# Final RMSNorm of a two-block transformer: row transposes inside the last down projection, norm applied per token

### Which function is being tuned?

```python
def rmsnorm(x, w):
    x32 = x.astype(jnp.float32)
    y = x32 * lax.rsqrt(jnp.mean(x32 * x32, axis=-1, keepdims=True) + EPS)
    return (y * w.astype(jnp.float32)).astype(x.dtype)
...
    ff = (jax.nn.silu(u @ w_ffn_gate[l]) * (u @ w_ffn_up[l])) @ w_ffn_down[l]     # 2816 -> 1024
    h = h + g2 * ff
return rmsnorm(h, final_norm_w)          # (1, 512, 1024)
```

### What was edited?

Each finished tile of `h` is multiplied by the norm's gain alone (`gain_h`, on ScalarE) and turned into rows by four transposes, which TensorE runs after the next tile's first unit; PSUM banks 2 to 5 hold one block of 128 tokens each. After four tiles ScalarE copies the first halves of the rows to `rows`. The sums of squares are taken per token on partitions, by matmuls with one column of `ones` on the free side: one set for the first seven tiles (`sqsum`) ahead of the last unit, one for the eighth straight from its squares. The root is taken on a [128, 4] tile. At the end ScalarE scales the first half of each row block in place and VectorE the second half out of PSUM, with one value per partition.

```diff
--- before.py
+++ after.py
@@ -135,6 +135,9 @@
         sq = [tmp[3], tmp[4]]
         region = top[0]
 
+        rows = place("rows", [P, NB, D], F32, base + 16 * KIB)
+        gain_h = place("gain_h", [P, KT, S], F32, base + 32 * KIB)
+        last_var, last_log, last_root, last_rstd = (small[:, 34 + 4 * n:38 + 4 * n] for n in range(4))
         csil, lbound, gap = small[:, 0:8], small[:, 8:12], small[:, 12:16]
         neglam, subln8 = small[:, 16:17], small[:, 17:18]
         scale1, scale2 = small[:, 18:26], small[:, 26:34]
@@ -361,8 +364,9 @@
         x_in = sem("x_in")
         in_t = sem("in_t")
         out_in = sem("out_in")
-        fin_t = sem("fin_t")
-        fin_c = sem("fin_c")
+        f_ready, f_turned, f_moved = sem("f_ready"), sem("f_turned"), sem("f_moved")
+        f_sum, f_rstd, f_root = sem("f_sum"), sem("f_rstd"), sem("f_root")
+        f_late, f_early = sem("f_late"), sem("f_early")
 
         class Residual:
 
@@ -408,7 +412,7 @@
             dve.scalar_tensor_tensor(xl[:, m], h[:, m], column(gain, m), xh[:, m].bitcast(F32),
                                      ALU.mult, ALU.subtract).then_inc(r.x_lo.sem, 1)
 
-        def pool_squares(pool, r, prior, ada=None):
+        def pool_squares(pool, r, prior, ada=None, tiles=KT):
 
             def load_ada(start, stop):
                 for n in range(24 * ada + start, 24 * ada + min(stop, 24)):
@@ -422,7 +426,7 @@
             if prior is not None:
                 wait(pool, prior.total, 1)
             pool.memset(sqsum[:, :], 0.0).then_inc(r.added.sem, 1)
-            for m in range(KT):
+            for m in range(tiles):
                 if ada is not None:
 
                     load_ada(3 * m + 2, 3 * m + 5)
@@ -1039,8 +1043,9 @@
             load_units(sp, at1)
 
             for b in range(NB):
-                sp.wait_ge(fin_c, 2 * (b + 1))
-                sp.dma_start(out[0, b * P:(b + 1) * P, :], xin[:, b, :]).then_inc(out_in, 16)
+                sp.wait_ge(f_early, b + 1)
+                sp.wait_ge(f_late, b + 1)
+                sp.dma_start(out[0, b * P:(b + 1) * P, :], rows[:, b, :]).then_inc(out_in, 16)
             sp.wait_ge(out_in, 16 * NB)
 
         @block.gpsimd
@@ -1105,7 +1110,7 @@
             pool.dma_start(alibi[:, :, :], a["alibi"]).then_inc(at2.loaded, 16)
             normed(pool, U["diff"], lambda t: soft_pool(pool, at2, dprob, t), nothing, nothing, nothing, HG)
             pool_squares(pool, r2a, rx)
-            pool_squares(pool, r2f, r2a)
+            pool_squares(pool, r2f, r2a, tiles=KT - 1)
 
 
         @block.scalar
@@ -1272,7 +1277,29 @@
             modulate_act(act, "2", 24)
             ffn_act(act, U["gu2"], f2)
             act.preload_act_table_set(EXP_LN)
-            res_act(act, U["down2"], r2f, None)
+            u = U["down2"]
+            for n in range(u.count * u.body):
+                t, j = n // u.body, n % u.body
+                split_hi(act, u, ahead(u, t, j, t == u.count - 1))
+                if j % 3 == 2:
+                    m = n // 3
+                    if m >= 2:
+                        wait(act, r2f.added, m)
+                    wait(act, r2f.h_new, m + 1)
+                    residual_sq(act, r2f, m, m % 2)
+                    act.activation(gain_h[:, m], h[:, m], ACT.Copy, scale=column("final2", m)).then_inc(f_ready, 1)
+                    if m == 4:
+                        act.wait_ge(f_turned, 4)
+                        for b in range(NB):
+                            act.activation(rows[:, b, 0:S], ps[:, 2 + b], ACT.Copy).then_inc(f_moved, 1)
+            act.wait_ge(f_rstd, 1)
+            act.activation(last_log, last_var, ACT.Ln).then_inc(f_root, 1)
+            act.wait_ge(f_root, 1)
+            act.activation(last_root, last_log, ACT.Exp, scale=-0.5).then_inc(f_root, 1)
+            act.wait_ge(f_rstd, 4)
+            act.wait_ge(f_moved, NB)
+            for b in range(NB):
+                act.activation(rows[:, b, 0:S], rows[:, b, 0:S], ACT.Copy, scale=last_rstd[:, b:b + 1]).then_inc(f_early, 1)
 
         @block.vector
         def _(dve):
@@ -1593,15 +1620,20 @@
             wait(dve, r2a.rstd, 4)
             modulate_dve(dve, "2", scale2, 24)
             ffn_dve(dve, U["gu2"], f2, scaled=False)
-            res_dve(dve, U["down2"], r2f, None, modulation=40)
-            wait(dve, r2f.rstd, 4)
-            for m in range(KT):
-                dve.scalar_tensor_tensor(h[:, m], h[:, m], column("final2", m), rstd[:, :], ALU.mult, ALU.mult)\
-                   .then_inc(n_scaled["f"], 1)
+            res_dve(dve, U["down2"], r2f, None, modulation=40, refined=False)
+            dve.wait_ge(f_sum, 1)
+            dve.tensor_scalar(last_var, ps[:, 6, 0:NB], 1.0 / D, EPS, ALU.mult, ALU.add).then_inc(f_rstd, 1)
+            dve.wait_ge(f_root, 2)
+            dve.wait_ge(f_rstd, 1)
+            dve.tensor_tensor(last_var, last_var, last_root, ALU.mult).then_inc(f_rstd, 1)
+            dve.wait_ge(f_rstd, 2)
+            dve.scalar_tensor_tensor(last_var, last_var, -0.5, last_root, ALU.mult, ALU.mult).then_inc(f_rstd, 1)
+            dve.wait_ge(f_rstd, 3)
+            dve.scalar_tensor_tensor(last_rstd, last_var, 1.5, last_root, ALU.add, ALU.mult).then_inc(f_rstd, 1)
+            dve.wait_ge(f_rstd, 4)
+            dve.wait_ge(f_turned, KT)
             for b in range(NB):
-                for half in range(2):
-                    dve.wait_ge(fin_t, 2 * b + half + 1)
-                    dve.tensor_copy(xin[:, b, half * S:(half + 1) * S], ps[:, half]).then_inc(fin_c, 1)
+                dve.tensor_scalar(rows[:, b, S:2 * S], ps[:, 2 + b], last_rstd[:, b:b + 1], None, ALU.mult).then_inc(f_late, 1)
 
         @block.tensor
         def _(pe):
@@ -1846,17 +1878,37 @@
             res_pe(pe, U["mix"], r2a, oh, ol, mixed)
             ffn_pe(pe, U["gu2"], f2, n_lo["2"])
             wait(pe, f2.up, FT - 1)
-            res_pe(pe, U["down2"], r2f, acth, actl, f2.lo)
-
-            for b in range(NB):
-                for half in range(2):
-                    pe.wait_ge(n_scaled["f"], 4 * half + 4)
-                    if b:
-                        pe.wait_ge(fin_c, 2 * b + half - 1)
-                    for k in range(4):
-                        mm = pe.transpose(ps[:, half, k * P:(k + 1) * P], h[:, half * 4 + k, b * P:(b + 1) * P],
-                                          ident[:, :])
-                    mm.then_inc(fin_t, 1)
+            u = U["down2"]
+
+            def turn_rows(m):
+                pe.wait_ge(f_ready, m + 1)
+                if m == 4:
+                    pe.wait_ge(f_moved, NB)
+                for b in range(NB):
+                    mm = pe.transpose(ps[:, 2 + b, m % 4 * P:(m % 4 + 1) * P], gain_h[:, m, b * P:(b + 1) * P], ident[:, :])
+                mm.then_inc(f_turned, 1)
+
+            def sum_rows(squares, start):
+                for b in range(NB):
+                    mm = pe.matmul(ps[:, 6, b:b + 1], squares[:, b * P:(b + 1) * P], ones[:, 0:1], start=start and b == 0,
+                                   stop=not start, skip_group_check=True)
+                return mm
+
+            for n in range(u.count * u.body):
+                t, j = n // u.body, n % u.body
+                m = n // 3
+                if j % 3 == 0:
+                    wait(pe, r2f.h_new, m - 1)
+                if n == u.count * u.body - 1:
+                    wait(pe, r2f.added, KT)
+                    sum_rows(sqsum, True)
+                product(pe, u, t, j, m % 2, acth, actl, 8 * (j % 3), start=j % 3 == 0, stop=j % 3 == 2,
+                        ready=f2.lo if m == 0 else None)
+                if m and j % 3 == 0:
+                    turn_rows(m - 1)
+            wait(pe, r2f.squared, KT)
+            sum_rows(sq[(KT - 1) % 2], False).then_inc(f_sum, 1)
+            turn_rows(KT - 1)
 
 
 # ---- launch: one core; inputs and outputs as the reference has them ----
```

### What did one profiled run look like?

The page is one execution under the profiler, slowest core; times in us unless marked ns, Lnnn a source line. Parts: engine busy times, 40 slices in busy tenths (PEclk is TensorE's granted clock), DMA queues, the critical chain, the costliest instruction groups (busy, mean ns, idle before and its releaser), DMA issues.

```text
span 2125.9 us, 25274 instructions
## 1 busy us (share of the span) xinstructions
PE 1948.2 (92%) x8968; PEld 1559.3 (73%) x8968; DVE 1210.1 (57%) x1648; ACT 839.4 (39%) x1098; POOL 233.6 (11%) x204
## 2 busy tenths in 40 slices
PE   6999999999999999999999994977489779999996
PEld 4887778888887777788888883765366558888885
DVE  4444354444798766554444887787756454444333
ACT  3666544444223444444443222444324334444221
POOL 2000020000111000010000113354312110000000
PEclk8999999999999999999999997999699799999998
DMA  3111123222554322223223552111021113222331
GB/s 126 60 59 59 40 76 113 91 97 89 171 178 161 107 92 79 70 90 99 99 99 97 193 195 84 60 40 40 20 80 60 40 60 99 99 99 93 95 91 47
DMA packets 56149, 193.53 MB, mean 91 GB/s; under 512 B 6944, under 2 KB 7456, under 8 KB 55968
## 3 DMA queue, kind: packets, MB, share of 16 engines
q1 hardware_dynamic: 48576, 165.05, 23.4%
q0 software_dynamic: 7520, 27.79, 3.8%
HBM read 186.52 MB, written 2.10 MB: 89 GB/s over the span
## 4 chain that ended last, share of the span: by engine, by line
PE 79%; DVE 9%; issue 6%; ACT 3%; POOL 2%; DMA 0%; SPq 0%; POOLq 0%; DVEq 0%; ACTq 0%
PE ps L338 23%; PE ps L340 22%; PE ps L339 22%; PE ps L817 1%; PE ps L1662 1%; PE ps L1787 1%; PE ps L835 1%; DVE wlo L323 1%; POOL qlev L1089 1%; PE ps L1667 1%; PE ps L1643 1%; PE ps L1679 1%; PE ps L856 1%; DVE tmps L1488 1%; POOL sqsum L431 1%
## 5 line engine op out<-in xcount | busy, mean ns | idle before, releaser
L338 PE MATMUL ps<-xh,whi 128*128 128x512 f32 x1536 | 609.2, 397 | 29.2 <-DVE xl L797 16.4
L340 PE MATMUL ps<-xh,wlo 128*128 128x512 f32 x1536 | 602.4, 392 | 0.0
L339 PE MATMUL ps<-xl,whi 128*128 128x512 f32 x1536 | 602.2, 392 | 0.0
L323 DVE TENSOR_TENSOR wlo<-raw,whi 128x1024 fp32r<-128x1024 f32 (+1 forms) x292 | 363.9, 1257 | 210.3 <-ACT whi L312 206.2
L312 ACT ACTIVATE whi<-raw 128x1024 fp32r<-128x1024 f32 (+1 forms) x304 | 311.3, 1037 | 237.5 <-PE ps L340 229.1
L338 PEld LDWEIGHTS ps<-xh,whi 128*128 128x128 f32 x1536 | 290.8, 189 | 103.5 <-issue 24.9
L340 PEld LDWEIGHTS ps<-xh,wlo 128*128 128x128 f32 x1536 | 291.1, 190 | 61.7
L339 PEld LDWEIGHTS ps<-xl,whi 128*128 128x128 f32 x1536 | 291.1, 190 | 58.9 <-issue 0.7
L338 PE MATMUL ps<-acth,whi 128*128 128x512 f32 x528 | 212.1, 402 | 0.3
L340 PE MATMUL ps<-acth,wlo 128*128 128x512 f32 x528 | 208.6, 395 | 0.0
L339 PE MATMUL ps<-actl,whi 128*128 128x512 f32 x528 | 208.3, 395 | 0.0
(11 more groups left out here) (233 smaller groups left out, 2380.2 us busy)
## 6 DMA issues: line engine op xcount, KB each, us to landing
raw<-in_gu SPq DMA_DIRECT2D x132, 512.0 KB, 3.3
raw<-in_down SPq DMA_DIRECT2D x48, 512.0 KB, 4.0
raw<-in_qkv SPq DMA_DIRECT2D x24, 512.0 KB, 4.4
wada<-in_ada POOLq DMA_DIRECT2D x24, 512.0 KB, 3.6
tmps<-in_ada POOLq DMA_DIRECT2D x24, 512.0 KB, 3.5
raw<-in_qkvb SPq DMA_DIRECT2D x24, 512.0 KB, 3.6
raw<-in_down SPq DMA_DIRECT2D x24, 384.0 KB, 3.1
raw<-in_recur SPq DMA_DIRECT2D x16, 512.0 KB, 3.3
```

The lines of the kernel that those rows point to most:

```text
L323: eng.tensor_tensor(wlo[:, s, 0:n], raw[:, s, 0:n], whi[:, s, 0:n].bitcast(F32), ALU.subtract).then_inc(lo_done, 1)
L338: pe.matmul(ps[:, bank], whi[:, s, w], hi[:, k0 + k], start=start and k == 0, stop=False)
L339: pe.matmul(ps[:, bank], whi[:, s, w], lo[:, k0 + k], start=False, stop=False)
L340: mm = pe.matmul(ps[:, bank], wlo[:, s, w], hi[:, k0 + k], start=False, stop=stop and k == n - 1)
```

### What were the times without the change?

| | |
|---|---|
| time, median of 3 runs | 2129.65 us (2125.1 to 2130.29) |
| the profiled execution: its own time | 2127.69 us |
| the profiled execution: its span | 2125.9 us |
| TensorE busy | 1948.2 us, 92% of the span |
| VectorE busy | 1210.1 us, 57% |
| ScalarE busy | 839.4 us, 39% |
| GpSimd busy | 233.6 us, 11% |
| mean granted TensorE clock | 0.96 |

### What was expected?

TensorE was taken to bound the down projection, with a serial end after it. The first store near 2113.0 plus 7.4 us gave 2120.4 instead of 2125.9, 5.5 us less; the forecast was 2123.8 us, range 2119.5 to 2128.

### Did it help?

New time over old: 0.9959, so close to no change.

| | before | after |
|---|---|---|
| time, median of 5 runs | 2126.31 us (2125.1 to 2130.29) | 2118.66 us (2116.62 to 2120.59) |
| the profiled execution: its own time | 2127.69 us | 2116.62 us |
| its span | 2125.9 us | 2114.8 us |
| TensorE busy | 1948.2 us | 1942.2 us |
| VectorE busy | 1210.1 us | 1196.1 us |

The ratio of after to before over all runs is 0.9959, 95% interval 0.9945 to 0.9974: faster by 0.41%, or 5.5 to 11.7 us. The medians alone lie 7.65 us apart, 0.36%. The kernel before now has five runs instead of the three of the table ahead of the prediction, and its median moved from 2129.65 to 2126.31 us.

What follows compares the result with a forecast made beforehand.

Steps and rivals of the forecast that it cites:

- 7.8 us of TensorE work added to a full stream: Down projection: the moved transposes (6.3 us) and four one-column sums (1.5 us) delay the last residual update to near 2108.2.
- a shorter serial end after it: After the last product: eight scalings (5.39 us), 28 of 32 transposes and the full-width norm steps leave the end.
- a store that becomes the limit: At the end: stores come every 0.7 us instead of every 1.9; 2.1 MB at 422 GB/s take 5.0 us.
- 28 transposes in the stream at 0.227 us each: Inside the down projection: 28 transposes at 5.44/24 = 0.227 us each add 6.3 us to TensorE's gapless stream.
- the level of the weight load, 0.188 us: Cheaper case: transposes inside the running stream cost 0.188 us each, which would give 1 us more.
- four one-column sums ahead of the last unit: Ahead of the last product: each sum is two weight loads, eight loads at 0.188 us, 1.5 us in all.
- From the last residual update to the first store: Serial end: update 0.75, square 0.7, sums 1.5, rstd chain or transposes 1.1, scaled block 0.7; first store near 2113.0.
- the sums there: Last sums of squares, after the last residual update and square in the end: 1.5 us.
- the small root chain: In the end after the last sums: the small rstd chain, or the last four transposes, takes 1.1 us.
- the first scaled block: In the end, last step before the first store is issued: scaling the first block takes 0.7 us.
- From the first store to the end: Stores: data flows 0.8 us after issue, 5.0 us of transfer, end 1.6 us after the last data; 7.4 us.
- No wait was created in the down projection: Scalar's added work was expected to fit; otherwise TensorE waits and its clock falls, 2133 us; slower by over 0.3% had 0.08.

### Why the direction was right and the size and range were wrong

The prediction was a sum: 7.8 us of TensorE work added to a full stream, a shorter serial end after it, and a store that becomes the limit; 5.5 us less in all, 2123.8 us, range 2119.5 to 2128. Measured were 2118.66 us, 7.65 us less than the median before, outside the range by 0.8 us. In the profiles, the time from the start of the last gate/up matmul to the end of the span fell by 10.3 us. The point forecast was on the right side, but the chances had put 0.50 on a change within 0.3% and 0.42 on what came, faster by more than that.

**The main cause of the measured outcome.** The serial end after the last product fell from 26.4 to 12.6 us, for a price of 3.5 us in the down projection. The larger part is the norm per token on partitions. With the sums and the root put back to full width, transposes still in the stream, the end was 6.5 us longer (5.6 us net of the sums that left the down projection), and the kernel took 2122.15 us. The 5.6 us include 1.35 us for turning the full-width root into one value per token, a step that only that run has. The other 4.7 us of the 10.3 are what is left without the narrow sums: scaling is one pass at the very end, instead of 5.4 us of scaling followed by transposes and copies, and the stores follow each other without gaps (7.0 us from the first to the end, not 8.95). That second part was not divided further by a run; its traces put 5.3 us ahead of the first store and 2.0 us after it, less 2.6 us for the transposes in the stream.

**Part of it is the clock.** In the old end the granted clock was 0.50 at the sum and at the first transposes. With TensorE kept busy there and nothing else changed, it stayed at 1.00 and the end fell from 26.4 to 23.5 us, the kernel from 2126.7 to 2124.14 us. In the changed kernel the clock is 1.00 at the last transposes without such help; with the full-width sums and root it was 0.50 again when `rstd` was transposed (1.11 us for four, against 0.63 us for four in the changed kernel). So up to 2.9 us of the 13.8 by which the end shrank can be the clock, and the prediction had no term for it. How much of them it is was not measured apart.

**Not the cause: where the transposes stand.** With the per-token norm kept and all 32 transposes after the last product, the kernel took 2117.36 us, no slower than the 2118.66 us of the change. The down projection got 2.6 us shorter and the end 3.5 us longer.

**The step that failed.** The prediction priced 28 transposes in the stream at 0.227 us each, 6.3 us. The number is true of the end that it was read from, where the granted clock was 0.50 (1.2 GHz) from the sum at 2103.3 us on, after TensorE had stood idle since its last product at 2100.4 us. Inside the down projection the clock is 1.00 (2.4 GHz), and a transpose costs 0.11 us by the timeline of one group, 3.1 us for all; the lengths of the whole down projection with and without them give 2.6 us. Doing each of them four times added 9.2 us for 84, again 0.11 each. Keeping TensorE busy in the old end, with nothing else changed, kept the clock at 1.00 and took four transposes there from 1.12 to 0.66 us. The prediction did see the level of the weight load, 0.188 us, as a cheaper case; that too is above the real step of 0.11 us: a recorded duration is not the step from one instruction to the next.

The Trainium skill's page TensorE: Matmul & The Clock Gate, section "What's actually happening", has these two levels, half rate when the array has been idle and full rate when busy; the traces here agree, 0.50 in the old end and 1.00 in the stream. By that rule the row had to be halved before it was moved; as an estimate from that page 6.3 us would have become 3.2 us.

**A smaller miss of another kind.** The four one-column sums ahead of the last unit were priced at 1.5 us, eight loads of 0.188 us. The count of eight was right, but they cost 0.88 us, 0.11 us for each, at the same clock of 1.00. The loads overlap: the other eight, recorded at 0.19 us each, took 0.97 us together in the end. Together the stream was priced at 7.8 us and grew by 3.5 us. These 4.3 us are nearly all of the 4.8 us between the 5.5 us forecast and the 10.3 us of the profiles; the other 0.5 us lies in the end.

**What held.** From the last residual update to the first store the prediction gave 4.8 us, and it was 4.7. That close a match has some luck in it: the sums there were priced at 1.5 us and took 1.05, while the small root chain was priced at 1.1 us and took 1.27, and the first scaled block at 0.7 us and took 0.83. From the first store to the end it gave 7.4 us with the store as the limit, and it was 7.0, at 392 to 418 GB/s without a gap. No wait was created in the down projection: TensorE was busy for 34.00 of 34.00 us around ScalarE's four copies and 13.00 of 13.00 us near the end, and ScalarE took the added 7.0 us (seven scalings of 0.71 us and 2.0 us of copies) in its idle time.

**The base.** The prediction subtracted from 2129.65 us, a median of three runs; the kernel before has 2126.31 us over five and 2126.7 over 27. That moved the forecast up by about 3 us. 2129.65 us less the 5.5 us of the sum is 2124.15 us, not 2123.8; the other 0.35 us has no term. Without the shift of the base and without the 3.2 us too much for the transposes the forecast would have been near 2117, and either alone would have put 2118.66 inside a range moved along with it. The base itself had moved by 0.16%, more than half of the 0.26% that was forecast, so the number and its range missed by the base as well as by the transposes.

### What carries over to other kernels?

Before a duration is moved from one stretch to another, compare the granted clock of the two: here a transpose read at 0.227 us in a sparse end cost 0.11 us in a full stream. Where a norm ends a kernel, one value per token on partitions shortens the serial sums and root (from the last residual update to the first scaling 3.9 us here, where it was 9.2), and lets the scaling be the last pass into the store. Moving the transposes into the full TensorE stream bought nothing measurable here: what left the end came back in the stream. And where the effect is a few us, take the base from more than three runs.

### What did the runs show of the hardware?

The clock rose in a stream of nothing but transposes. In the end of the kernel before, TensorE ran only transposes from 2115.07 us on, and the granted clock went from 0.50 to 1.00 at about 2119.7 us:

```profile
2118.50:2119.00 0.50, 0.50 (x3) 0.11 (x2) 0.38 (x1) 0.00 (x0) 0.00 (x0) 0.50 1.03 426
...
2119.50:2120.00 0.50, 0.50 (x4) 0.36 (x3) 0.23 (x1) 0.00 (x0) 0.00 (x0) 0.75 0.57 238
2120.00:2120.50 0.50, 0.50 (x5) 0.28 (x3) 0.46 (x1) 0.00 (x0) 0.00 (x0) 1.00 0.99 410
```

The Trainium skill's page TensorE: Matmul & The Clock Gate, section "Part 4: PE-mode transpose", says that the full rate "doesn't engage" for transposes; here the float32 transposes reached it, and the measurement decides. The same section's figure of about 275 ns for one 128x128 transpose agrees with the median of 272 ns recorded at full clock, but that is the time of one and not the step between two, which was 110 ns. In the old end, most of it at a clock of 0.50, the median recorded was 421 ns:

```profile
L1857 PE MATMUL ps<-ident,h x32: 272/421/477, 2112.4 to 2121.2; 128*128 128x128 f32 x32
```

So the recorded time of one transpose grew 1.55 times at half the clock, from 272 to 421 ns, while the time of many in a row went about with the clock: sixteen transposes of the run with all of them at the end took 1.91 us at clock 1.00 and 3.17 us at a mean of 0.59.
